# A hybrid decoder layer with expert retrieval: stages of tokens 256-519 and the samples' mixers placed beside the gathers of tokens 0-255

### Which function is being tuned?

```python
def token_mixers(xn, conv_buf, s_delta, s_ret, ...):
    proj = einsum('bld,de->ble', xn, w_in)           # q/k/v, gates, selectors
    o_a, s_delta_new = gated_delta(q_a, k_a, v_a, beta, logd, s_delta)
    o_a = rmsnorm(o_a, gn_a) * silu(gate_a)
    o_b, s_ret_new = retention(rope(q_b), rope(k_b), v_b, s_ret)
    o_b = rmsnorm(o_b, gn_b) * silu(gate_b)
    merged = sigmoid(sel_a) * (o_a @ w_br_a) + sigmoid(sel_b) * (o_b @ w_br_b)
    return merged @ w_out, conv_new, s_delta_new, s_ret_new

def peer(h, w_q, keys, u_tab, v_tab):                # 8 heads, 16 of 128*128 experts each
    s = einsum('thpd,hpkd->thpk', h @ w_q, keys)
    s_top, i_top = top_k(s, 16)
    best, sel = top_k(s_top[:, :, 0, :, None] + s_top[:, :, 1, None, :], 16)
    gate = softmax(best)
    act = gelu(einsum('td,thkd->thk', h, u_tab[eidx]))
    return einsum('thk,thkd->td', gate * act, v_tab[eidx])

h = x + token_mixers(rmsnorm(x), ...)
y = rmsnorm(h + peer(rmsnorm(h), ...))
```

### What was edited?

Tokens are put into two groups: tokens 0-255 (early) and tokens 256-511 with the samples (late). Norm, input projections and the prompt's mixers run for all tokens as before. Gating, branches, output projection, second norm and queries then run for the early group; the sample mixers and the same phases for the late group follow, and each of these phases carries a fixed number of gather slots (`STEPS_BESIDE`, 248 in all), which its engines issue at set points between their own instructions. PE, DVE and ACT run their side of a slot five slots later than POOL issues it. The branch and output projections are new functions that take the weights in their own buffers, once for each group. What is left of the slots runs in a last phase, `finish`. Rows of the second table are still taken from slot 48 on, 208 of them up to slot 256.

```diff
+STEPS_BESIDE = {"open": 16, "delta_s": 36, "ret_s": 34, "gate_a": 11, "gate_b": 18, "branches": 39, "w_out": 23,
+                "norm2": 11, "queries": 60}
...
+class Group:
+
+
+    def __init__(self, *tiles):
+        self.tiles, self.rows = tiles, [ROWS[t] for t in tiles]
+        self.at, self.n = tiles[0] * P, sum(ROWS[t] for t in tiles)
+        self.span = slice(self.at, self.at + self.n)
+        self.chunks = sum(r == P for r in self.rows)
+        self.prompt = self.chunks * P
+        self.samples = NS in self.rows
+        self.name = "ab"[int(self.samples)]
+
+    def col(self, t):
+
+        return slice(t * P, t * P + self.rows[t])
+
+
+EARLY, LATE = Group(0, 1), Group(2, 3, 4)
...
-def norm_and_turn(k, name, src, gain, hi, lo, load=None, plus=None, stores=(), extra=(), keep=None):
+def norm_and_turn(k, name, g, src, gain, hi, lo, load=None, stores=(), extra=(), keep=None, scratch=None, bg=Idle()):
...
-def delta_sample(k, a, o, pre, v_tok, beta, logd):
+def delta_sample(k, a, o, g, qk, v_tok, beta, logd, bg=Idle()):
...
+
+            @block.gpsimd
+            def _(pool):
+                bg.pool(pool)
...
                     dve.wait_ge(loaded[b // 2], 16)
-                    dve.tensor_tensor(S[:, b, :, :], S[:, b, :, :], head_bc(bg[:, 0, b, :], P, P),
+                    dve.tensor_tensor(S[:, b, :, :], S[:, b, :, :], head_bc(spr[:, 0, b, :], P, P),
                                       ALU.mult).then_inc(ready, 1)
+                    bg.dve(dve, 0.25 * (b + 1) / NS)
...
                     fence(dve, dve.tensor_tensor(S[:, b, :, :], S[:, b, :, :], x, ALU.add), upd, b + 1)
+                    bg.dve(dve, 0.25 + 0.5 * (b + 1) / NS)
+                bg.dve(dve)
...
+def branches(k, a, g, oa, ob, sel_dram, hi, lo, bg=Idle()):
...
+                for n in range(len(tiles) + 1):
+                    if n < len(tiles):
+                        lower(n)
+                    if n:
+                        merge(n - 1)
+                    if n > DC + 1:
+                        lower_x(n - 2 - DC)
+                    bg.dve(dve, n / len(tiles))
+                lower_x(DC - 1)
...
+                for n, (br, c) in enumerate(tiles):
+                    pe.wait_ge(split, n + 1)
+                    wait(pe, taken, n - 3)
+                    x_hi, x_lo = inner[br]
+                    mm3(pe, k.pb[n % 4][:, 0:g.n], chunks[br], lambda x, i: x[:, i, :], w_hi[n % 2], w_lo[n % 2],
+                        lambda x, i: x[:, i, :], x_hi, x_lo).then_inc(products, 1)
+                    bg.pe(pe, (n + 1) / len(tiles))
...
+                for n in range(HP):
+                    lower(n)
+                    if g.samples:
+                        bg.dve(dve, (n + 1) / HP)
+                    elif n in (3, 5):
+                        ex.open(dve, n // 2 - 1)
+                    elif n > 5:
+                        bg.dve(dve, (n - 5) / (HP - 6))
...
+    HALFWAY, V_HALFWAY = 2 * HK, 13 * TOPK
+    SAMPLES_AT = 24
+    LATER = 3
+    STEPS = SLOTS + LAG
+    BEHIND = {"pool": 0, "dve": 5, "act": 5, "pe": 5}
...
+    def wanted(self, n):
+
+        if n < self.START:
+            return 0
+        if n < self.HALFWAY:
+            return (n + 1 - self.START) * self.V_HALFWAY // (self.HALFWAY - self.START)
+        if n < self.SLOTS:
+            left = self.SLOTS - self.LAG - self.V_HALFWAY
+            return self.V_HALFWAY + (n + 1 - self.HALFWAY) * left // (self.SLOTS - self.HALFWAY)
+        return n + 1 - self.LAG
+
+    def allot(self, steps):
+
+        self.start, self.end = self.end, self.end + steps
+        return self
+
+    def until(self, engine, part):
+
+        stop = min(self.STEPS, max(0, self.start + int((self.end - self.start) * part) - self.BEHIND[engine]))
+        first, self.done[engine] = self.done[engine], max(self.done[engine], stop)
+        return range(first, self.done[engine])
...
+    def pool(self, pool, part=1.0):
+
+        for n in self.until("pool", part):
+            u, i = divmod(n, TOPK)
+            if n < self.SLOTS:
+                if i == 0 and u < self.SAMPLE:
+                    pool.wait_ge(self.idx_ready, self.place[u] + 1)
+                if i == 0 and u == self.SAMPLE:
+                    pool.wait_ge(self.sample_in, 32)
+                wait(pool, self.dotted, n - RING + 1)
+                pool.indirect_dma_start(self.u_row[:, n % RING, :], None, self.a["peer_u"][0],
+                                        bass.IndirectOffsetOnAxis(ap=self.index_of(n), axis=0)).then_inc(self.u_loaded[n % RING], 16)
+            for m in self.downs[n]:
+                wait(pool, self.v_done, m - RING + 1)
+                pool.indirect_dma_start(self.v_row[:, m % RING, :], None, self.a["peer_v"][0],
+                                        bass.IndirectOffsetOnAxis(ap=self.index_of(m), axis=0)).then_inc(self.v_loaded[m % RING], 16)
+
+    def pe(self, pe, part=1.0):
+
+        for n in self.until("pe", part):
+            for m in self.downs[n]:
+                t = m // HK
+                r = ROWS[t]
+                if m % HK == 0 and t == self.TILES:
+                    pe.wait_ge(self.summed, 1)
+                pe.wait_ge(self.v_loaded[m % RING], 16 * (m // RING + 1))
+                pe.wait_ge(self.spread_done, m + 1)
+                first, last = m % HK == 0, m % HK == (HK if t < self.TILES else PER_ROW) - 1
+                for c in range(2):
+                    ins = pe.matmul(self.acc(t)[0:r, c, :], self.spread[:, m % RING, 0:r],
+                                    self.v_row[:, m % RING, c * 512:(c + 1) * 512], start=first, stop=last)
+                ins.then_inc(self.v_done, 1)
+
+    def act(self, act, part=1.0, also=None):
+
+        for n in self.until("act", part):
+            for m in self.downs[n]:
+                act.wait_ge(self.coef_done, m // TOPK + 1)
+                wait(act, self.v_done, m - RING + 1)
+                what = self.k.eye if m < self.TILES * HK else self.k.whose
+                act.activation(self.spread[:, m % RING, 0:what.shape[1]], what, ACT.Copy,
+                               scale=self.coef[:, m:m + 1]).then_inc(self.spread_done, 1)
+            u, i = divmod(n - self.LATER, TOPK)
+            if 0 <= u <= self.SAMPLE and i == len(self.slots(u)) - 1:
+                if u == self.SAMPLES_AT + 2:
+                    self.weight(act, self.SAMPLE)
+                if u < self.SAMPLE:
+                    self.weight(act, u)
+                s = self.slots(u)
+                act.wait_ge(self.dotted, s.stop)
+                act.activation(self.coef[:, s.start:s.stop], self.coef[:, s.start:s.stop], ACT.Gelu).then_inc(self.gelu_done, 1)
+            if also is not None:
+                also(n)
...
+    def dve(self, dve, part=1.0, also=None):
+
+        for n in self.until("dve", part):
+            u, i = divmod(n, TOPK)
+            if n < self.SLOTS:
+                self.dot(dve, n)
+            here = self.after.get(u, ())
+            if here and i % (4 // len(here)) == 1:
+                turn = i // (4 // len(here))
+                self.retrieve(dve, here[turn // 4], turn % 4)
+            if i == 4 + self.LATER and 1 <= u <= self.SAMPLE + 1:
+                self.weigh(dve, u - 1)
+            if n == TOPK * (self.SAMPLES_AT + 3) + 8:
+                self.sample_gates(dve)
+            if also is not None:
+                also(n)
+
...
+        def feed_forward(g, hi, lo, ex=None):
+            count = len(g.rows)
+            allot = lambda name: ex.allot(STEPS_BESIDE[name]) if g.samples else idle
+            with ExitStack() as c:
+                w_raw = [k.sb(f"wq_raw{b}_{g.name}", [P, DC, P], F32, c) for b in range(2)]
+                with ExitStack() as c2:
+                    h_tok = k.sb("h_tok_" + g.name, [P, count, D], F32, c2)
+                    with ExitStack() as c3:
+                        w_out(k, a, g, hi, lo, k.sb("x_again_" + g.name, [P, count, D], F32, c3), h_tok, allot("w_out"))
+                    if g.samples:
+                        ex.x_ffn[LATE] = k.sb("x_ffn_late", [P, count, D], side="right")
+                    else:
+                        ex = Experts(k, a)
+                    stores = [(h_store[g.at + t * P:g.at + t * P + r, :], h_tok[0:r, t, :]) for t, r in enumerate(g.rows)]
+                    loads = [(w_raw[n][:, :, :], columns(a["peer_wq"][0], n * P, P)) for n in range(2)]
+                    if not g.samples:
+                        loads.append((ex.spare_keys(), keys_in))
+                    norm_and_turn(k, "norm2", g, h_tok, k.vecs[:, DC:2 * DC], hi, lo, stores=stores, extra=loads,
+                                  keep=(ex.x_ffn[g], a["norm_ffn"]), scratch=None if g.samples else ex.u_row, bg=allot("norm2"))
+                queries(k, a, g, hi, lo, w_raw, keys_in, ex, ex.allot(STEPS_BESIDE["queries" if g.samples else "open"]))
+            return ex
+
+        with ExitStack() as first:
+            early = first.enter_context(ExitStack())
```

(127 more changed lines are left out.)

941 lines of the change are left out of this document (501 added, 440 removed).

### Where does the old version spend its time?

The page is one execution under the profiler, slowest core; times in us unless marked ns, Lnnn a source line. Parts: engine busy times, 40 slices in busy tenths (PEclk is TensorE's granted clock), DMA queues, the critical chain, the costliest instruction groups (busy, mean ns, idle before and its releaser), DMA issues.

```text
span 2557.6 us, 24977 instructions
## 1 busy us (share of the span) xinstructions
PE 1958.5 (77%) x8692; PEld 1209.0 (47%) x8692; DVE 1361.5 (53%) x2783; ACT 576.7 (23%) x1167; POOL 1238.0 (48%) x1083
## 2 busy tenths in 40 slices
PE   4998698769786886967867777777777777776778
PEld 3988698459744876963322222222223222222222
DVE  2135453531556334795466666666666656666541
ACT  4223122022101324232112121121222112221121
POOL 0011110010103002367777777777777777777774
PEclk9998799579878887988999999999999999999999
DMA  3311110232131422699999999999999999999997
GB/s 99 106 43 50 45 50 14 70 113 66 46 124 56 166 99 75 216 326 352 383 363 385 389 385 388 371 372 372 387 380 364 376 369 386 361 384 354 389 409 279
DMA packets 247130, 636.91 MB, mean 249 GB/s; under 512 B 21071, under 2 KB 106383, under 8 KB 246626
## 3 DMA queue, kind: packets, MB, share of 16 engines
q0 software_dynamic: 149760, 545.33, 56.1%
q1 hardware_dynamic: 97258, 90.18, 11.1%
HBM read 617.59 MB, written 17.93 MB: 248 GB/s over the span
## 4 chain that ended last, share of the span: by engine, by line
POOL 20%; DMA 19%; PE 11%; issue 7%; DVE 3%; ACT 0%; DVEq 0%; POOLq 0%
DMA v_row<-in_peer_v,ex_eidx 19%; POOL v_row L1661 10%; POOL ex_u_row L1656 10%; PE ps L1712 9%; DVE ex_u_row L1870 1%; PE ps L535 1%; PE ps L537 1%; PE ps L536 1%; DVE ex_w_lo L1804 0%; DMA ex_u_row<-in_peer_u,ex_eidx 0%; ACT ex_w_hi L1739 0%; DVE ex_hot L1855 0%; DVE ex_hot L1853 0%; DVE ex_res L1857 0%; ACT ex_keysT L1771 0%
## 5 line engine op out<-in xcount | busy, mean ns | idle before, releaser
L1712 PE MATMUL ps<-v_row,ex_spread 128*128 128x512 f32 (+1 forms) x2080 | 1034.6, 626 | 366.7 <-DMA v_row<-in_peer_v,ex_eidx 336.3
L1870 DVE CUSTOM_DVE_ANT_0 ex_u_row<-ex_u_row,x_ffn 128x1024 f32<-128x1024 f32 x512 | 626.7, 1228 | 509.9 <-DMA ex_u_row<-in_peer_u,ex_eidx 505.2
L1712 PEld LDWEIGHTS ps<-v_row,ex_spread 128*128 128x128 f32 (+1 forms) x2080 | 361.5, 191 | 1022.5 <-DMA v_row<-in_peer_v,ex_eidx 712.1
L1661 POOL DMA_INDIRECT v_row<-in_peer_v,ex_eidx x512 | 580.2, 1133 | 161.7 <-issue 96.0
L1656 POOL DMA_INDIRECT ex_u_row<-in_peer_u,ex_eidx x512 | 546.0, 1066 | 212.0 <-issue 150.3
L1756 ACT ACTIVATE ex_spread<-square,ret_tables 128x128 f32<-128x128 f32 (+1 forms) x520 | 184.6, 393 | 691.6 <-PE ps L1712 445.0
L328 POOL TENSOR_TENSOR x_ffn<-norm_xn,norm_gains_row 128x1024 f32<-128x1024 f32 (+1 forms) x5 | 14.0, 2810 | 181.9 <-ACT norm_xn L283 181.9
L1750 ACT ACTIVATE ret_tables<-ret_tables 128x16 f32<-128x16 f32 (+1 forms) x33 | 7.1, 215 | 418.1 <-DVE ret_tables L1870 418.1
L584 POOL TENSOR_TENSOR dp_w_lo<-dp_w_raw,dp_w_hi 128x1024 fp32r<-128x1024 f32 x8 | 19.2, 2407 | 166.1 <-ACT dp_w_hi L610 166.1
L535 PE MATMUL ps<-proj_b_whi,x_lo 128*128 128x256 f32 (+1 forms) x320 | 90.8, 284 | 9.2 <-DVE proj_b_wlo L476 9.2
L584 POOL TENSOR_TENSOR cv_w_lo<-cv_w_raw,cv_w_hi 128x1024 fp32r<-128x1024 f32 x7 | 17.5, 2506 | 153.6 <-ACT cv_w_hi L610 153.6
(11 more groups left out here) (394 smaller groups left out, 3608.9 us busy)
## 6 DMA issues: line engine op xcount, KB each, us to landing
wq_raw<-in_peer_wq SPq DMA_DIRECT2D x16, 512.0 KB, 6.4
ex_u_row<-in_peer_u,ex_eidx POOLq DMA_INDIRECT x512, 6.4
v_row<-in_peer_v,ex_eidx POOLq DMA_INDIRECT x512, 6.4
proj_a_raw<-in_w_in SPq DMA_DIRECT2D x7, 1024.0 KB, 4.9
proj_b_raw<-in_w_in SPq DMA_DIRECT2D x7, 1024.0 KB, 5.1
dp_w_raw<-in_w_in SPq DMA_DIRECT2D x8, 512.0 KB, 3.9
S_sample<-in_state_ret SPq DMA_DIRECT2D x1, 4096.0 KB
out_ret_s<-S_sample SPq DMA_DIRECT2D x4, 1024.0 KB, 4.5
```

The lines of the kernel that those rows point to most:

```text
L1661: pool.indirect_dma_start(v_row[:, n % RING, :], None, a["peer_v"][0], bass.IndirectOffsetOnAxis(ap=index_of(n), axis=0)).then_inc(v_loade ...
L1712: ins = pe.matmul(k.pv[t % 2][0:r, c, :], spread[:, n % RING, 0:r], v_row[:, n % RING, c * 512:(c + 1) * 512], start=first, stop=last)
L1870: dve.tensor_tensor_reduce(u, u, x, 1.0, 0.0, ALU.mult, ALU.add, coef[:, n:n + 1]).then_inc(dotted, 1)
```

### How long did it take before?

| | us |
|---|---|
| median of 3 runs | 2566.35 (2563.39 to 2575.22) |
| the profiled execution's own time | 2559.4 |
| its span in the profile | 2557.6 |

### Did it help?

The kernel now needs 2.8% more time.

The kernel became slower: 2640.84 us (median of 10 runs, 2626.89 to 2652.28) against 2566.04 us before, a ratio of 1.0279 (95% interval 1.0252 to 1.0306), 72 us more. The profiled execution has a span of 2629.1 us, 71.5 us above that of before.

The account below looks back on a forecast made before the run. The prediction took the DMA engines to bound the kernel once gathers start (0.99 busy, 376 GB/s). Its sum was 2566 - 199 (earlier gathers) + 80 (moved bytes) + 45 (barriers), about 2490 us, between 2425 and 2590 us.

Parts of the forecast that it names:

- an earlier first gather: Ahead of the gathers: sample mixers leave and other stages run for fewer tokens, so first gathers come about 199 us earlier.
- 95 were counted: Gating, branches and output projection ahead of the gathers, for 256 of 520 tokens: 95 us saved, as weight work stays.
- The byte term: Beside the gathers: about 36 MB moved at 376 GB/s is 96 us, some 16 us fit elsewhere, 80 us come back.
- the allowance of 5 us for each of nine barriers: Late stages: nine blocks, each with a barrier of all engines, were allowed 5 us each, 45 us.
- a ring of seven row buffers: At the late stages' barriers: a row ring of seven was said to cover some of a pause.
- mean shares in the gathers alone: TensorE 75% and VectorE 60% busy in the gathers; they should hold some 220 and 130 us more over 700 us.
- strongest way to end slower: In-order queues stop feeding gathers for TensorE's added 220 us; with 45 us of barriers, 2630 us; slower overall had chance 0.18.

### Why was the prediction wrong?

The prediction said 2490 us, faster; it was 2640.84 us, slower by 2.8%. Its sum was the time before, less 199 us for an earlier first gather, plus 80 us for the bytes that now move beside the gathers, plus 45 us for barriers.

The earlier gathers were right in size, in part by luck. The first gather was forecast 199 us earlier and came 202 us earlier (846 in place of 1048 us). The samples' two mixers gave their 104 us; gating, branches and output projection gave 83 us where 95 were counted; the second norm and the first queries, which now run for fewer tokens ahead of the first gather, gave 18 us that were not counted at all.

The main cause of the slower kernel is that the stages of the late group (tokens 256-511 and the samples) hardly ran beside the gathers: from the first gather to the end it took 274 us more, against 202 us gained. Seven of the late stages take 272 us by themselves, and their 312 gathers 437 us at the steady rate; beside each other they took 666 us, where one after the other is 709 us. With these stages run alone and their gathers in a block behind them (464 us there) the kernel took 145 us more than before; placing them beside the gathers won back 74 us of it. Half of the 145 us is the work itself: gating, both projections and norm took 166 us for the first group and, with the samples' mixers, 272 us for the second, where all of them had taken 363 us for all tokens.

The byte term was too small. The moved bytes were forecast as 36 MB and were 37.6 MB, but they were charged at the gathers' 376 GB/s and 16 us of it were taken as free. Direct transfers beside the gathers took 124 us more of all DMA engines, 304 GB/s, and the gathers themselves 18 us more. This is a term of 142 us where 80 us were set. The packets show a difference: those of the gathers average 3.6 KB (545.33 MB in 149,760), those of the direct transfers 0.7 KB (48.16 MB in 66,128). The Trainium skill, "DMA: Bandwidth & Descriptors", section "Why small descriptors are slow (HBM only)", names an overhead that is fixed for each packet and each descriptor; this trace agrees in direction (304 against 376 GB/s), and no run changed the size of the packets to show that it is the cause.

The step that failed most was the allowance of 5 us for each of nine barriers, with a ring of seven row buffers for each table to cover the rest. DMA engines idled 132 us more, not 45 us. These 87 us and the 62 us that the bytes were short make nearly the whole miss of 151 us. About half of the idle time beside the late stages, 71 of some 139 us, lies around the nine stage boundaries, which cost some 8 us each and not 5; GpSimd, which issues the gathers, waited 42.7 us behind five barriers alone, and at the start of the retention stage VectorE stood 18.61 us behind a load. The other half lies inside the stages, for which the sum had no term. In the middle of the delta rule VectorE was full (86.4 of 90.0 us) and DMA engines idled for 22 us; in the projections TensorE waited again and again for ScalarE's side of a gathered row, which stood behind the product that TensorE had just made (25.1 us in the middle of the branches). The prediction read TensorE's and VectorE's mean shares in the gathers alone (75% and 60%) as room for the late work. Such a mean does not tell when an engine that works in order comes to the gathers' part: in the middle of the output projection TensorE was busy for 65 of 65 us.

The forecast's strongest way to end slower, in-order queues stopping the gathers for TensorE's added work, gave 2630 us and came within 11 us of the time. But its cause is not confirmed: with one of three late products kept, 59 us of TensorE's busy time less, the kernel took 2641.93 us, no less. So the nearness of the number counts as luck.

No single limit that was tried is the cause, and the gains do not add. With eight gather slots put ahead of each late stage the time changed by -2 us, with 12.2 MB of the late weight loads left out by -1 us, with two of three late products left out by +3 us, all within the intervals (10 to 17 us to either side). The first two together gave 37 us, the last two 28 us. With all three the kernel was still 27 us above the one before. The reading that fits is that what was freed of one was idle because the next engine in line was as late; in the branches with shorter loads the DMA share fell from 0.88 to 0.81 and the stage was no shorter. How much of the 71 us around the boundaries is the barrier and how much the loads and steps at either side stays open: five slots in flight or one at a stage's end differed by only 24 us, and no kernel without the barriers, or with another number of slots beside a stage, was tried.

### What carries over to other kernels?

Before work is moved beside a stream that holds the DMA engines at 0.99, charge its bytes at the rate that transfers of their kind reach there (304 and not 376 GB/s here), and take as hidden only what a trace of the stage alone shows to be free on each engine, not what mean shares over long stretches leave. With engines that work in order, a stage of short dependent steps beside a stream can take nearly the sum of both, as 666 of 709 us here; and splitting a stage into two groups pays its fixed part twice before any overlap begins. Where one edit after another gains nothing, try two together: limits of the same height hide each other.

### What did the runs show of the hardware that was not expected?

Less work made what was left on TensorE slower. With one product of three the granted clock of the late output projection went from 0.89 to 0.78, and its 92 row sums (the matmuls that add up gathered rows of the second table) took 48.1 in place of 43.2 us. In the two other kernels with single products they took 46.6 and 45.6 us. The row sums alone, in the changed kernel and in the one with single products (length, busy us of PE, clock, DMA share, GB/s):

```profile
1424.89:1521.92 97.03, 43.22 (x92) 0.89 0.84 304
```

```profile
1423.03:1525.32 102.29, 48.07 (x92) 0.78 0.82 288
```

The same is seen in the changed kernel by itself. Right after the pause at the start of the retention stage four row-sum matmuls took 3.78 us; in the middle of the branches, after TensorE had been busy, four took 1.96 us:

```profile
1011.74 3.75 PE L1611 MATMUL ps<-v_late,square 8*128 8x512 f32 x4 [21.60 <-PEq L210]
1015.41 3.78 PE L2086 MATMUL ps<-ex_v_row,ex_spread 128*128 128x512 f32 x4
...
1296.23 1.96 PE L2086 MATMUL ps<-ex_v_row,ex_spread 128*128 128x512 f32 x4 [1.16 <-ACT ex_spread L2097]
```

That is a factor of 1.9. The granted clock of these two stretches was 0.50 and 1.00, the clock's two levels, 1.2 and 2.4 GHz. TensorE had stood idle for 21.60 us until 1011.74 us, just ahead of the first, and for 1.16 us between bursts of work ahead of the second. So a pause cost TensorE twice: the time in which it waited, and slower matmuls after it. The mean granted clock was 0.53 in the late delta rule and 0.99 in the gathers behind the stages. The Trainium skill, "TensorE: Matmul & The Clock Gate", section "HAM oscillation — how this bites in real kernels", tells of a kernel whose waits for DMA let the clock fall again and again; this trace agrees in that slow matmuls follow a pause, with the 3.78 and 1.96 us above, though the pause here was at a stage boundary. How much of the loss beside the gathers is due to the clock was not measured.
